# A chunked recurrence: strict scores applied in quarters, diagonal blocks copied by ScalarE, and a new order of the steps

### What is the reference?

```python
def step(S, inp):
    rt, wt, kt, vt, at, bt = inp
    S = (S * wt[:, :, None, :] + jnp.einsum('bhvk,bhk->bhv', S, at)[..., None] * bt[:, :, None, :]
         + vt[..., None] * kt[:, :, None, :])
    return S, jnp.einsum('bhvk,bhk->bhv', S, rt)
xs = (r, w, k, v, -kk, kk * a)     # 16 heads of 64, 1024 tokens
S, ys = lax.scan(step, s0, xs)
```

### What does the change do?

Products: strict(A K) V leaves out the quarter that the strict mask makes zero. Each head now has three 64 x 64 products (two diagonal quarters and one corner) in place of one of 128 x 128, with the corner product of the inverse (pX64) put between them; A S is split into 64 x 64 as well. Even and odd halves of the sum lie in different banks, so one filler product with a block of zeros clears what no product writes, ScalarE copies bank 7 and VectorE adds bank 6. GpSimd's masked copies of the diagonal blocks (i_Xa, i_XT) become ScalarE's plain copies into tiles cleared once. The orders of all four engines are new; VectorE's step begins with the turn of level 8 that ended it before.

```diff
-        BG = Order(sem("sc_pool"), "rk:s rkm:i R:s b:s xad:i diag:i sum:o kp:p o:o", AHEAD, -3, ITEMS + 1, ITEMS)
-        BA = Order(sem("sc_act"), "tV:i nc:i t32:n n:i w21:n tB:i t64:n x21:n t:s D:n t2:i pe0:s tK:i y:o rkc:i t4:i ln:s ysq:o rs:s iP:s t8:i yln:o yrs:o sq:p t16:i ygn:o", AHEAD, -3, ITEMS + 1, ITEMS)
-        BV = Order(sem("sc_dve"), "B:i xs16:n x16:n st:o cs:s mid:s ct:i ak:i xi:i xt:i S:o cc:s tr:n dm:n bv:i rb:i xs2:i x2:i ss:s rhs:n xs4:i x4:i kkn:s u:n K:s xs8:i x8:i yn:o A:s", AHEAD, -3, ITEMS + 1, ITEMS)
-        BP = Order(sem("sc_pe"), "pX32:n pAK:i pT64:n pbon:i pRB:i pX64:n pT2:i pAS:n pX2:i ptK:i pRK:i pkk:s pT4:i pcen:o pX4:i pU:n pT8:i pvar:o pX8:i pBU:n ptV:s pT16:i pX16:i pN:s pT32:i ptB:s pY:n", AHEAD, -3, ITEMS + 1, ITEMS)
+        BG = Order(sem("sc_pool"), "kp:s rk:s rkm:i R:s b:s sum:o o:o", AHEAD, -3, ITEMS + 1, ITEMS)
+        BA = Order(sem("sc_act"), "t16:n nc:i xd:n t32:n n:i xa:n w21:n tB:i x21:n t64:n t:s t2:i y:o pe0:s rhs7:n tK:i rkc:i t4:i iP:s ysq:o ln:s rs:s D:n t8:i yln:o yrs:o tV:s sq:p ygn:o", AHEAD, -3, ITEMS + 1, ITEMS)
+        BV = Order(sem("sc_dve"), "x8:n A:i B:i xs16:n x16:n ct:i xi:i cs:s st:o S:o xt:i mid:s bv:i cc:s ak:i tr:n rb:i xs2:i x2:i dm:n rhs:n ss:s K:s xs4:i x4:i u:n kkn:s xs8:i yn:o", AHEAD, -3, ITEMS + 1, ITEMS)
+        BP = Order(sem("sc_pe"), "pX32:n pAK:i pT64:n pbon:i pX64:n pAS:n pT2:i pRB:i ptK:i pX2:i pRK:i pkk:s pT4:i pcen:o pX4:i pU:n pT8:i pvar:o pX8:i ptV:s pT16:i pN:s pX16:i ptB:s pT32:i pBU:n pY:n", AHEAD, -3, ITEMS + 1, ITEMS)
...
-                if live_i:
-                    pool.wait_ge(BV.sem, BV.of("x16", i))
-                    if i:
-                        pool.wait_ge(BP.sem, BP.of("pU", i - 1))
-                    spread = lambda w, blocks: i_X[:, i % 2, w, :, :].rearrange("p h (r t) -> p h r t", r=1).broadcast_to([P, GH, blocks, 32])
-                    on_diagonal = lambda blocks: m_bd32[:, 0:32 * blocks].rearrange("p (h r t) -> p h r t", h=1, r=blocks).broadcast_to([P, GH, blocks, 32])
-                    tt(i_Xa[:, :, :].rearrange("p h (r t) -> p h r t", t=32), spread(0, 2), on_diagonal(2), ALU.mult).then_inc(BG.sem, BG.turn("xad", i))
-                    tt(i_XT[:, :, :].rearrange("p h (r t) -> p h r t", t=32), spread(1, 4), on_diagonal(4), ALU.mult).then_inc(BG.sem, BG.turn("diag", i))
...
+            part = lambda h, a, b: PS[half(b), 6 + a, DH * h:DH * h + DH]
+            state = lambda j: q_S[:, j % NG, (j // NG) % 2, :, :]
+            nothing = m_incl[half(1), 0:DH]
...
                 if live_n:
                     pe.wait_ge(BV.sem, BV.of("ak", n))
                     pe.wait_ge(BA.sem, BA.of("tV", n))
@@ -2882,22 +2864,35 @@
                         pe.wait_ge(GM.sem, GM["S"] + START)
                     if n:
                         pe.wait_ge(BV.sem, BV.of("S", n - 1))
+                        pe.wait_ge(BV.sem, BV.of("tr", n - 1))
+                    pe.wait_ge(BA.sem, BA.of("t64", n))
+                    pe.wait_ge(BA.sem, BA.of("x21", n))
+                    pe.wait_ge(BA.sem, BA.of("xd", n))
+                    S = state(n)
+                    mm(PS[half(0), 7, 0:GP * DH], nothing, S[half(1), :, :].rearrange("p q v -> p (q v)"), start=True, stop=False, skip_group_check=True)
+                    for h in range(GH):
+                        V = [t_V[half(a), n % 3, P * (h % GP) + DH * (h // GP):P * (h % GP) + DH * (h // GP) + DH] for a in range(2)]
+                        for a, b in ((0, 0), (1, 1), (0, 1)):
+                            mm(part(h, a, b), g_AK[half(a), n % 2, h, half(b)], V[a], start=(h == 0), stop=False, skip_group_check=True)
+                        ins = mm(PS[half(0), 3, DH * h:DH * h + DH], i_T64[half(1), h, :], i_XT[half(1), h, DH:P], start=True, stop=True)
+                    ins.then_inc(BP.sem, BP.turn("pX64", n))
...
                     for q in range(GP):
-                        for e in range(2):
-                            mm(PS[:, 6 + e, DH * q:DH * q + DH], g_AK[:, x, GP * e + q, :], t_V[:, n % 3, P * q + DH * e:P * q + DH * e + DH],
-                               start=(q == 0), stop=False, skip_group_check=True)
-                    for q in range(GP):
-                        for e in range(2):
-                            ins = mm(PS[:, 6 + e, DH * q:DH * q + DH], f_A[half(e), x, q, :], S[half(e), q, :],
-                                     start=False, stop=True, skip_group_check=True)
+                        for e, b in ((0, 0), (1, 1), (0, 1), (1, 0)):
+                            ins = mm(part(GP * e + q, e, b), f_A[half(e), n % 2, q, half(b)], S[half(e), q, :], start=False, stop=True, skip_group_check=True)
                     ins.then_inc(BP.sem, BP.turn("pAS", n))
                 if live_i:
-                    pe.wait_ge(BA.sem, BA.of("t2", i))
-                    if live_n:
-                        pe.wait_ge(BV.sem, BV.of("tr", n))
-                    level_X(Xi).then_inc(BP.sem, BP.turn("pX2", i))
+                    pe.wait_ge(BV.sem, BV.of("xt", i))
+                    level_T(1, i).then_inc(BP.sem, BP.turn("pT2", i))
+                    pe.wait_ge(BG.sem, BG.of("R", i))
+                    pe.wait_ge(BV.sem, BV.of("ak", i))
+                    scores(0, f_B, f_R[:, i % 3, :, :]).then_inc(BP.sem, BP.turn("pRB", i))
...
+                if live_s:
+                    pe.wait_ge(in_b[s % 2], 16 * (s // 2 + 1) + START)
+                    if s >= 3:
+                        pe.wait_ge(BA.sem, BA.of("yln", s - 3))
+                    else:
+                        pe.wait_ge(BV.sem, BV.of("ss", s))
+                    turn(f_in["v"][:, s % 2, :, :]).then_inc(BP.sem, BP.turn("ptV", s))
...
+                    pe.wait_ge(BV.sem, BV.of("u", n))
+                    pe.wait_ge(BA.sem, BA.of("tB", n))
                     for q in range(GP):
                         for e in range(2):
-                            ins = mm(PS[half(e), 5, P * q:P * q + P], q_u[:, e, q, :], g_RB[:, x, GP * e + q, :], start=False, stop=True, skip_group_check=True)
+                            col = slice(P * q + DH * e, P * q + DH * e + DH)
+                            ins = mm(PS[half(e), 7, DH * q:DH * q + DH], t_B[:, n % 2, col], q_u[:, e, q, :], start=False, stop=True, skip_group_check=True)
+                    ins.then_inc(BP.sem, BP.turn("pBU", n))
...
+                    act.wait_ge(BV.sem, BV.of("x16", n))
+                    if n:
+                        act.wait_ge(BP.sem, BP.of("pU", n - 1))
+                    for b in range(4):
+                        ins = nc.scalar.copy(i_XT[quad(b), :, quad(b)], i_X[quad(b), n % 2, 1, :, :])
+                    ins.then_inc(BA.sem, BA.turn("xd", n))
...
+                    act.wait_ge(BV.sem, BV.of("xs16", n))
+                    if n:
+                        act.wait_ge(BP.sem, BP.of("pT64", n - 1))
+                    for b in range(2):
+                        ins = nc.scalar.copy(i_Xa[quad(b), :, quad(b)], i_X[quad(b), n % 2, 0, :, :])
+                    ins.then_inc(BA.sem, BA.turn("xa", n))
...
+                if live_n:
+                    act.wait_ge(BP.sem, BP.of("pAS", n))
+                    if n:
+                        act.wait_ge(BP.sem, BP.of("pU", n - 1))
+                    nc.scalar.copy(flat(q_rhs), PS[:, 7, :]).then_inc(BA.sem, BA.turn("rhs7", n))
...
+                if live_n:
+                    turn_X(8, n)
                 if live_i:
+                    dve.wait_ge(BV.sem, BV.of("kkn", i))
+                    dve.wait_ge(BA.sem, BA.of("pe0", i))
+                    stt(f_A[:, i % 2, :, :], f_kk[:, :, :], -1.0, f_Pe[:, :, 0:P], ALU.mult, ALU.mult).then_inc(BV.sem, BV.turn("A", i))
                     dve.wait_ge(BG.sem, BG.of("b", i))
                     dve.wait_ge(BA.sem, BA.of("iP", i))
                     tt(f_B[:, :, :], f_b[:, :, :], f_iP[:, :, :], ALU.mult).then_inc(BV.sem, BV.turn("B", i))
+                piece(0)
                 if live_n:
                     add_X(16, n)
                     turn_X(16, n)
...
                 if live_i:
                     dve.wait_ge(BA.sem, BA.of("nc", i))
                     tt(i_C[:, :, :, :], i_nc[:, :, :].rearrange("p (o h) t -> p o h t", o=1).broadcast_to([P, 5, GH, 32]),
                        m_lev[:, :, :].rearrange("p l (o t) -> p l o t", o=1).broadcast_to([P, 5, GH, 32]), ALU.mult).then_inc(BV.sem, BV.turn("ct", i))
-                    dve.wait_ge(BP.sem, BP.of("pAK", i))
-                    tt(g_AK[:, i % 2, :, :], two_banks(0), every(m_strict, GH), ALU.mult).then_inc(BV.sem, BV.turn("ak", i))
                     dve.wait_ge(BV.sem, BV.of("ct", i))
                     tt(i_X[:, i % 2, 1, :, :], i_C[:, 0, :, :], every(m_ic, GH), ALU.add).then_inc(BV.sem, BV.turn("xi", i))
-                    dve.wait_ge(BV.sem, BV.of("xi", i))
-                    nc.vector.transpose(wide(i_X[:, i % 2, 0, :, :]), wide(i_X[:, i % 2, 1, :, :])).then_inc(BV.sem, BV.turn("xt", i))
+                if live_s:
```

(128 more changed lines are left out.)

226 lines of the change are left out of this document (99 added, 127 removed).

### What did one profiled run look like?

One profiled execution on the slowest core, in us unless ns is written; L12 is line 12 of the kernel. 1 busy time (PEld: TensorE's weight loads), 2 busy tenths in 40 slices (PEclk: granted clock), 3 DMA queues, 4 the chain that ended last, 5 costly groups with the idle time before them and its releaser, 6 DMA issues.

```text
span 3255.9 us, 71713 instructions
## 1 busy us (share of the span) xinstructions
PE 3060.6 (94%) x31500; PEld 2880.4 (88%) x31500; DVE 1614.8 (50%) x2107; ACT 915.1 (28%) x1528; POOL 1403.8 (43%) x1046
## 2 busy tenths in 40 slices
PE   7999989989999999979999899999988999999997
PEld 6989856989999999969999777878878999999996
DVE  5032264238666631254222266898623866663125
ACT  4132265232111111133211245555433211111112
POOL 3322320225777743421433344554332577774320
PEclk8999998899999999989999899999989999999998
DMA  3343453222223243212422322222143122324311
GB/s 100 119 134 109 151 169 116 81 96 61 79 79 111 79 137 137 56 69 113 142 91 91 91 76 77 63 62 59 36 172 97 59 79 79 111 79 137 137 43 62
DMA packets 342464, 312.14 MB, mean 96 GB/s; under 512 B 35335, under 2 KB 303059, under 8 KB 341020
## 3 DMA queue, kind: packets, MB, share of 16 engines
q1 hardware_dynamic: 325706, 275.99, 27.8%
q10 hardware_dynamic: 16466, 31.83, 2.6%
HBM read 212.79 MB, written 94.62 MB: 94 GB/s over the span
## 4 chain that ended last, share of the span: by engine, by line
PE 43%; DVE 6%; issue 2%; ACT 1%; SPq 1%; DMA 1%; POOL 0%; ACTq 0%; DVEq 0%; POOLq 0%
PE PS L521 17%; PE PS L688 12%; PE PS L2807 2%; PE PS L2819 1%; PE PS L2813 1%; PE PS L2801 1%; PE PS L2887 1%; DVE act_lo L2516 1%; PE PS L2797 1%; PE PS L702 1%; PE PS L2793 1%; PE PS L2922 1%; PE PS L2873 0%; PE PS L2891 0%; SPq L496 0%
## 5 line engine op out<-in xcount | busy, mean ns | idle before, releaser
L521 PE MATMUL PS<-act_hi,w_hi 128*128 128x344 f32 x1992 | 640.8, 322 | 33.8 <-DVE act_lo L2150 16.8
L521 PE MATMUL PS<-act_lo,w_hi 128*128 128x344 f32 x1992 | 637.1, 320 | 0.0
L521 PE MATMUL PS<-act_hi,w_lo 128*128 128x344 f32 x1992 | 636.7, 320 | 0.0
L502 POOL CAST w_hi<-w_raw 128x1024 fp32r<-128x1024 f32 (+1 forms) x119 | 129.2, 1086 | 1074.5 <-PE PS L521 560.5
L521 PEld LDWEIGHTS PS<-act_hi,w_hi 128*128 128x128 f32 x1992 | 375.9, 189 | 39.6 <-issue 24.2
L521 PEld LDWEIGHTS PS<-act_lo,w_hi 128*128 128x128 f32 x1992 | 375.9, 189 | 0.0
L521 PEld LDWEIGHTS PS<-act_hi,w_lo 128*128 128x128 f32 x1992 | 375.9, 189 | 0.0
L688 PE MATMUL PS<-T,wq_S 128*128 128x258 f32 x2880 | 365.7, 283 | 0.0
L688 PE MATMUL PS<-act_hi,wq_A 128*128 128x258 f32 x1920 | 364.5, 282 | 0.0
L688 PEld LDWEIGHTS PS<-T,wq_S 128*128 128x128 f32 x2880 | 354.4, 189 | 0.0
L688 PEld LDWEIGHTS PS<-act_hi,wq_A 128*128 128x128 f32 x1920 | 305.4, 190 | 0.0
(11 more groups left out here) (596 smaller groups left out, 5917.1 us busy)
## 6 DMA issues: line engine op xcount, KB each, us to landing
hidd<-hid_out SPq DMA_DIRECT2D x44, 516.0 KB, 3.3
w_raw<-in_ffn_w_gate_dram SPq DMA_DIRECT2D x44, 512.0 KB, 4.8
w_raw<-in_ffn_w_up_dram SPq DMA_DIRECT2D x44, 512.0 KB, 6.0
w_raw<-in_ffn_w_down_dram SPq DMA_DIRECT2D x32, 512.0 KB, 3.9
hid_in<-hidd SPq DMA_DIRECT2D x28, 516.0 KB, 7.3
proj<-stage ACTq DMA_DIRECT2D x24, 516.0 KB, 2.7
xT<-xkeep SPq DMA_DIRECT2D x3, 4128.0 KB, 17.8
rw<-z_st SPq DMA_DIRECT2D x24, 516.0 KB, 2.8
```

What stands on the lines that cost most here:

```text
L502: nc.gpsimd.tensor_copy(w_hi[:, u, 0:kts, :], w_raw[:, u, 0:kts, :]).then_inc(w_hi_done, 1)
L521: mm = nc.tensor.matmul(PS[:, 3 * u + c, 0:CH], w[:, u, kt, :], x[:, kt, CH * c:CH * c + CH], start=(kt == 0 and part == 0), stop=(kt == k ...
```

### How fast was the old version?

| | before |
|---|---|
| time, median of three | 3282.68 us |
| profiled execution, its own time | 3257.57 us |
| its span | 3255.9 us |
| TensorE / VectorE / ScalarE / GpSimd busy over the span | 94% / 50% / 28% / 43% |
| first and last corner product L2873 of the 16 items start at | 1886.8 and 2354.3 us |
| GpSimd's i_XT (L2767) and i_Xa (L2766), 2100 to 2300 us, mean of one | 2868 and 1266 ns |
| ScalarE: a copy of 32 x 256 (L3041); a copy of 128 x 512 (L3075) | 363 ns; 590 ns |
| scores of 16 passes (L2807) on the chain, as a rule | 1.09 us |

### What was predicted before the run?

TensorE, busy 437 of 467.5 us, was taken to set the pace. Shorter products 13 us plus idle time 12, less stops 4 and the mask's place 6, gave about 15 us faster: 3268 us, range 3240 to 3292.

### Did it help?

The edit saved 1.3% of the run time.

The kernel took 3244.3 us (3240.2 to 3248.4, four runs) against 3285.7 for the kernel before beside it (3276.8 to 3298.5): a ratio of 0.9874, interval 0.9847 to 0.9902, 41 us or 1.3% faster. Its profiled execution took 3248.4 us with a span of 3246.7, only 9 us under the span traced before.

A forecast was written before the change was run, and what follows sets the result against it.

The forecast's parts named there:

- quarter products: TensorE: 96 passes of 64 x 64 at about 30 ns plus a filler replace 4.04 us a step, saving 13 us.
- what the order brings: TensorE's idle time: 12 of 30 us given back to the order and GpSimd's relief, by judgement.
- GpSimd's relief: GpSimd loses 4.1 us of copies a step, which should shorten VectorE's slowed instructions; counted within the 12 us.
- the strict mask's later place on VectorE: VectorE: mask behind three pieces of the sample's update may hold the R-B scores and slow the clock, costing 6 us.
- added stops inside groups: TensorE: some 50 more passes a step bring stops without a wait slightly more often, costing perhaps 4 us in all.
- ScalarE's added work: ScalarE gains six copies and half of q_rhs, about 2.8 us at 52% busy, which fits.
- One row: TensorE stops 1.56 us inside a group about once a step; the next scores group takes 2.01 us, elsewhere 1.09.
- The strongest way to the other side: State's update last on TensorE: 1.5 us waiting before the product with S plus slow clock, 3305 us; slower by over 1% 0.08.

The follow-up runs named there:

- two traces of before: The kernel before, unchanged, profiled twice: 3257.6 us in the first trace, its fastest execution, and 3274.6 us in the second.

### Why was the prediction right in direction and 24 us short?

The forecast was 3268 us, 3240 to 3292, with 0.24 for faster by over 1%; the kernel took 3244.3 us, 1.3% faster. The range held it near its lower end, and the terms of the sum behind it came out otherwise than forecast.

**The main cause is the order.** With the quarter products and ScalarE's copies kept and the order of before put back on all engines, the kernel took 3278.5 us, a ratio of 0.999 to before; with the new order it takes 3244.3. So the order is worth 34 us of 41 (38 by the ratios), and without it the two other parts are worth nothing that can be measured. The two kernels that keep the new order and lack one other part both stay clear of before: 3251.3 us without the quarters, 3258.0 without ScalarE's copies. Putting back only the first half of a step's order on TensorE and VectorE, in the kernel without the quarters that took 3251.3 us, gave 3272.8; putting back only TensorE's last third gave 3264.9.

**The step that failed: what the order brings.** The prediction counted TensorE's 30 us of idle time, gave 12 of them back to the order and to GpSimd's relief together as a judgement, and charged 6 us for the strict mask's later place on VectorE: 6 us net, where the order is worth 34 and the relief 14. The charge did not come: in the trace after, TensorE waited for the mask twice, 2.0 us in all, and no fall of the clock followed either wait. What the judgement left out is what the old order cost. With the old first half put back, the 15 steps between the first and the last corner product grew by 21.0 us. Of these, 13.9 are idle time: waits for a small product of the samples at the end of VectorE's chain of scan, mask and first level, waits of level 8 for VectorE, and longer stops. The other 7.1 are busy time, and 18.5 us more passed at 1.2 GHz: at the end of the first of those waits the clock fell, and the three groups behind it took 2.08, 2.01 and 1.89 us in place of about 1.09. In 15 steps the time at 1.2 GHz is 14.2 and 27.5 us in two traces of before, 27.6 with the old first half and 9.9 after. The idle time that the prediction started from showed only the waits, not the slow passes behind them, which count as busy. Which piece of the first half makes the difference was not run by itself.

**The quarter products: near the forecast by luck.** The prediction took 30 ns a pass, 0.8 us a step or 13 us in all, and 4 us for added stops inside groups, so 9 us net. The passes took 20 ns, and the same work fell from 4.04 to 1.97 us, 2.07 us a step or 33 in all. Yet with the quarters undone the kernel took 3251.3 us, so they bring 7 us (14 by the ratios): over 15 steps TensorE was busy 25 us less and its stops inside groups grew from 10.6 to 36.1 us. The prediction named these stops, and sized them at a sixth. Two terms were mis-sized by 20 us or so each, and the errors cancel. Each stop of over 0.7 us ended 2.2 to 3.2 us after a 16 KB block of instructions started to load, so TensorE had most likely run out of instructions; no run changed their supply.

**GpSimd's relief: right in kind, and worth 14 us.** With GpSimd's masked copies back the kernel took 3258.0 us (19 us by the ratios). VectorE's scan takes 3.37 us beside them and 1.22 without, and TensorE waited 12.6 us for the strict mask behind it. ScalarE's added work, 245 to 287 us busy of some 450, fitted as expected.

**One row was read too broadly.** From one place the prediction said that about once a step TensorE stops and its next scores take 2.01 us. Stops do come nearly that often (11 of over 0.8 us in 15 steps), but the clock fell only three times in these steps. And that trace was the old kernel's fastest execution: a second one had 27.5 us at the low clock and 8.5 us more in the same steps.

**The strongest way to the other side did not come.** The state's update at the end of TensorE's step was to make A S wait 1.5 us a step. In the 15 steps after, TensorE waited once ahead of the filler that reads the state S, 1.0 us, and ScalarE's copy ended that wait. The short scan is not what saved it: with GpSimd's copies back and the scan at 3.37 us there was again only one such wait, of 1.0 us and for the same copy.

The parts do not add up: 34 for the order, 14 for the copies and 7 for the quarters are 55, and the whole is 41. Each was priced with the two others in place, and they depend on each other: the quarters and the copies bring nothing without the order. What the new order brings without them was not run, nor how its gain splits further, within VectorE's first half or ScalarE's order.

### What carries over to other kernels?

When one engine looks 94% busy and its neighbour 78%, less work on the first may buy nothing: here TensorE was busy 11 to 17 us less in 15 steps and the kernel was no faster until the order changed. Look in the trace for waits of 1.5 us and more and for the passes behind them that take twice their normal time; here a new order that removed such waits was worth more than the work that the shorter products removed. Before splitting a product into more and shorter passes, look for stops inside groups that no semaphore explains.

### What did the runs show of the hardware?

- Passes of 64 x 64 with 64 columns that go round the four quarters of the array took 20 ns each (98 passes in 1.97 us, the filler among them), against 67 ns when all use one quarter.
- TensorE stops inside groups without a wait for a semaphore: 0.8 to 2.5 us each in the first trace of before, 18.7 us in 15 steps, and 36.1 after, with 6% more passes. All 41 stops of over 0.7 us in these two traces ended 2.2 to 3.2 us after the start of a 16 KB packet on TensorE's instruction queue, which carries 256 instructions. The longest stop or wait in the 15 steps is 1.9 us in the kernel after and 1.5 with whole products in the new order; in the two traces of before it is 2.5 and 2.9.
- In the two traces of before, each fall of the clock in the 15 steps came late in a stop or wait of TensorE of 1.0 us or more, or just behind it, and lasted 3.4 to 24 us; not every such stop was followed by a fall.
- The same scan on VectorE took 1.22 or 3.37 us, and a product of 4 columns 0.13 (after) or 1.64 (before, the mean), by whether GpSimd ran a large copy at that time.
